# State steps and group norm of a unit placed beside the solve of the next unit

### Which function is being tuned?

```python
# per head (64 x 64 state S), over the tokens of a sequence
def _wkv_step(S, inp):
    r, w, k, v, kk, a = inp
    sa = jnp.einsum('bhvk,bhk->bhv', S, kk)
    S = (S * w[:, :, None, :] - sa[..., None] * (kk * a)[:, :, None, :]
         + v[..., None] * k[:, :, None, :])
    o = jnp.einsum('bhvk,bhk->bhv', S, r)
    return S, o
...
    mean = jnp.mean(o, axis=-1, keepdims=True)
    var = jnp.mean(jnp.square(o - mean), axis=-1, keepdims=True)
    o = (o - mean) * lax.rsqrt(var + GN_EPS) * ln_g + ln_b        # group norm of each head
    o = o + jnp.sum(r * k * r_k, axis=-1, keepdims=True) * v
...
    y_conv = B * conv3(C * h) * silu(g_conv)
    y_rwkv = y_rwkv * silu(g_rwkv)
    y_mem  = _mem_attention(q_mem, mem_k, mem_v) * silu(g_mem)
    merged = sum_i sigmoid(m_i) * (y_i @ w_branch[i])
    return x + merged @ w_out, ...
```

### What does the change do?

The ring has six buffers instead of seven. Stages and state steps stand further apart, and the state steps (20.6 and later) lie in the round after the solve, beside the solve of the next unit. The dense places are spread evenly over the round; `behind`, which moved evictions of dense work away from those of the solve, is gone. The solve keeps PSUM banks 4 and 5, the state steps have bank 3 (U, and M in its upper half) and bank 7 (O), the group norm bank 6. The tiles which cross from solve to state steps are doubled (`tok`, `SBK`, `XZY`, `WT`), R and `kn2` have three copies, while A, `BTt`, `KTt`, `VTt` and `EB` have one. The product that was kept in `LV` is computed beside Y and evicted together with it into a fourth part of `XZY`.

```diff
-NS = 7
+NS = 6
...
 def stage_at(k):
-    return 3.4 + 1.25 * k
+    return 4.2 + 2.1 * k
...
 def chain_at(c):
-    return 11.8 + 1.8 * c
+    return 20.6 + 3.7 * c
...
-LN_AT = 12.5
-OPEN = sorted([1.25, 1.3, 3.15, 3.2]
-              + [stage_at(k) + z for k, n in enumerate((2, 2, 1, 1, 0, 1)) for z in (0.95, 0.97)[:n]] + [11.0, 11.1, 11.2]
-              + [chain_at(c) + z for c in range(4) for z in (0.25, 0.45, 0.95, 1.3)])
+LN_AT = 19.4
+OPEN = [round(0.3 + 0.66 * q, 2) for q in range(30)]
+SPARE = [z for q, z in enumerate(OPEN) if q % 6 != 3]
...
-def behind(z):
-
-    s = round_of(z)
-    for lo, hi in [(1.35, 2.31)] + [(stage_at(k) + 0.9, stage_at(k) + 1.36) for k in range(1, 6)] + [(chain_at(c) + 1.35, chain_at(c + 1) + 0.31) for c in range(3)]:
-        if lo <= z - s < hi:
-            return s + hi
-    return z
...
     def merge_r(self, p):
-        ready = UNITS[LAST[p]].at + 20.0 + 18.0 if p < NP - 1 else T_END + 18.0
+        ready = UNITS[LAST[p]].at + 42.0
...
     def scan_head(u):
...
-        for h in range(2):
-            yield 2.3 + 0.7 * h
+        for h in (1, 0):
+            yield 2.3 if h else 3.3
             E.wait_ge(S["dve_sc"], (g, "sk", h))
             for G in range(nG):
                 for x in range(2):
-                    ins = mm(SH[h][HS(x), G * 64:G * 64 + 64], K.SBK[HS(x), h, G, 0:64], K.i64b[HS(x), :])
+                    o = SH[h][HS(x), G * 128:G * 128 + 128]
+                    mm(o[:, 0:64], XZY[HS(x), 2 * h + G, 0:64], K.i64b[HS(x), :])
+                    ins = mm(o[:, 64:128], SBK[HS(x), h, G, 64:128], tok[HS(x), G, 3, HS(h)])
             ins.then_inc(S["pe_sc"].up((g, "y", h)), 1)
...
     def scan(u):
...
+            open_(C[:, G * 128:G * 128 + 128], K.WT[par][:, G, :, :].rearrange("p x t -> p (x t)"), M0[:, :], False, True).then_inc(
+                S["pe_sc"].up((g, "U", c)), 1)
             if c > 0:
-                E.wait_ge(S["dve_sc"], (g, "m0", c - 1))
...
+                E.wait_ge(S["pe_sc"], (g, "O", c - 1))
+            for h in range(2):
+                mm(O[HS(h), cc], tok[HS(x), G, 3, HS(h)], SBK[HS(x), h, G, 128:192], True, False)
+            mm(O[:, cc], M0[:, :], R[:, cc], False, False)
+            yield chain_at(c) + 1.85
             E.wait_ge(S["dve_sc"], (g, "u", c))
             for h in range(2):
-                ins = mm(MB[c % 2][HS(h), cc], K.tok[rows, G, 1, HS(h)], K.U[rows, G, HS(h)], False, True)
+                mm(Mo[HS(h), :], tok[rows, G, 2, HS(h)], tok[rows, G, 3, HS(h)], True, False)
+            for h in range(2):
+                ins = mm(Mo[HS(h), :], tok[rows, G, 1, HS(h)], K.U[rows, G, HS(h)], False, True)
             ins.then_inc(S["pe_sc"].up((g, "M", c)), 1)
             for h in range(2):
-                ins = mm(O[HS(h), cc], K.U[HS(x), G, HS(h)], K.SBK[HS(x), h, G, 64:128], False, True)
+                ins = mm(O[HS(h), cc], K.U[HS(x), G, HS(h)], SBK[HS(x), h, G, 0:64], False, True)
             ins.then_inc(S["pe_sc"].up((g, "O", c)), 1)
-            if c < 3:
-                early(c + 1)
...
     def post(u):
         g, n = u.g, u.n
-        O = ps[7]
-        yield 3.85
+        O = ps[6]
+        yield 16.7
...
-        K.EB = [sb(f"EB{q}", (128, 2, 129)) for q in range(2)]
+        K.EB = sb("EB", (128, 2, 129))
+        K.ee = sb("ee", (128, 3, 2))
...
-        K.AR = [sb(f"AR{q}", (128, 2, 256), BF16) for q in range(2)]
-        K.BTt = [bf(f"BTt{q}", 256) for q in range(2)]
-        K.KTt = [bf(f"KTt{q}", 256) for q in range(2)]
-        K.VTt = [bf(f"VTt{q}", 256) for q in range(2)]
-        K.tok = sb("tok", (128, 2, 4, 128), BF16)
-        K.SBK = sb("SBK", (128, 2, 2, 256), BF16)
-        K.XZY = sb("XZY", (128, 4, 192), BF16)
-        K.LV = sb("LV", (128, 4, 64), BF16)
-        K.WT = sb("WT", (128, 2, 2, 64), BF16)
+        K.AR = sb("AR", (128, 4, 256), BF16)
+        K.BTt, K.KTt, K.VTt = (bf(nm, 256) for nm in ("BTt", "KTt", "VTt"))
+        K.tok = [sb(f"tok{q}", (128, 2, 4, 128), BF16) for q in range(2)]
+        K.SBK = [sb(f"SBK{q}", (128, 2, 2, 192), BF16) for q in range(2)]
+        K.XZY = [sb(f"XZY{q}", (128, 4, 256), BF16) for q in range(2)]
+        K.WT = [sb(f"WT{q}", (128, 2, 2, 64), BF16) for q in range(2)]
```

More of the change, by code:

```diff
@@ L340, in __init__ @@
         self.xuse, self.xload, self.wuse, self.side = [], {}, {}, []
-        self.states = [(u.at + 17.6 + 0.8 * q, u.g, q) for u in UNITS if u.sample for q in range(4)]
+        self.states = [(u.at + 37.0 + 0.8 * q, u.g, q) for u in UNITS if u.sample for q in range(4)]
         self.places = open_places()
@@ L605 @@
 PLAN = Plan()
-T_FIN = max(T_END, PLAN.end(("cv", NP - 1, 7, "B")) - 14.0)
+T_FIN = max(T_END + 1.6, PLAN.end(("cv", NP - 1, 7, "B")) - 14.0)
 def taps_at(p, j):
@@ L613, in taps_at @@
         return z + 0.75, z + 0.95
-    z = next_free(behind(PLAN.end(("cv", p, j, "C")) + 0.15) + 0.5)
+    z = next_free(PLAN.end(("cv", p, j, "C")) + 0.15 + 0.5)
     return z, next_free(z + 0.1)
 def den_at(p, h):
-    return behind(PLAN.end(("mm", p, h, "den")) + 0.15)
+    return PLAN.end(("mm", p, h, "den")) + 0.15
 def in_order(streams):
@@ L1002, in scan_head @@
         if g >= 1:
[L1003 removed]
             E.wait_ge(S["act_sc"], (g - 1, "wt", 1))
[L1005 removed]
+        T0 = SH[0][:, :].bitcast(BF16)
         for G in range(nG):
[L1007 removed]
+            for q, src in enumerate((AR[:, 0, :], K.BTt, K.KTt, K.VTt)):
                 ins = tr(T0[:, G * 512 + q * 128:G * 512 + (q + 1) * 128], src[:, G * 128:(G + 1) * 128], K.identb[:])
         ins.then_inc(S["pe_sc"].up((g, "tr")), 1)
[L1010 to L1019 removed]
+        for h in (1, 0):
+            if h == 0:
+                yield 1.1
+                E.wait_ge(S["act_sc"], (g, "tok"))
+            for G in range(nG):
+                for x in range(2):
+                    o, rhs = SH[h][HS(x), G * 256:G * 256 + 256], AR[HS(h), 0:u.tri + 2:u.tri + 1, CH(G, x)]
+                    mm(o[:, 0:128], K.BTt[HS(h), CH(G, x)], rhs)
+                    ins = mm(o[:, 128:256], K.KTt[HS(h), CH(G, x)], rhs)
+            ins.then_inc(S["pe_sc"].up((g, "s2", h)), 1)
+        for h in (1, 0):
+            yield 2.3 if h else 3.3
             E.wait_ge(S["dve_sc"], (g, "sk", h))
@@ L1068, in scan @@
         g, par, j = u.g, u.par, u.j
-        AR, M0 = K.AR[par], K.M0[j % 2]
-        S0, MB, O = ps[3], (ps[6], ps[5]), ps[7]
+        R, M0, SBK, XZY, tok = K.AR[:, 1 + u.tri, :], K.M0[j % 2], K.SBK[par], K.XZY[par], K.tok[par]
+        C, O = ps[3], ps[7]
         open_ = E.mm_open
         yield from scan_head(u)
[L1073 to L1099, removed]
         for c in range(4):
@@ L1102, in scan @@
             cc = slice(c * 64, c * 64 + 64)
+            rows = slice(0, 64) if x == 0 else slice(0, 128)
+            Mo = C[:, 256 + c * 64:320 + c * 64]
             yield chain_at(c)
@@ L1114, in scan @@
-            rows = slice(0, 64) if x == 0 else slice(0, 128)
-            yield chain_at(c) + 0.7
+                if g >= 1:
+                    E.wait_ge(S["dve_sc"], (g - 1, "end"))
+                    E.wait_ge(S["dve_po"], (g - 1, "ot"))
+                if u.first:
+                    E.wait_ge(S["act_sc"], (g, "m0"))
+            elif c == 2:
+                E.wait_ge(S["dve_sc"], (g, "ns", 0))
+            else:
+                E.wait_ge(S["dve_sc"], (g, "m0", c - 1))
+            for h in range(2):
+                open_(C[HS(x), G * 128 + 64 * h:G * 128 + 64 * h + 64], XZY[HS(x), 2 * h + G, 64:128], XZY[HS(x), 2 * h + G, 192:256],
+                      h == 0, False)
@@ L1122, in scan @@
             ins.then_inc(S["pe_sc"].up((g, "O", c)), 1)
-            if c < 3:
-                early(c + 1)
     def scan_sample(u):
         g, par, j = u.g, u.par, u.j
-        AR = K.AR[par]
-        S0, S1, S2, S3, O = ps[3:8]
-        yield -1.0
+        R, SBK, XZY, tok, WT = K.AR[:, 1 + u.tri, :], K.SBK[par], K.XZY[par], K.tok[par], K.WT[par]
+        C, O = ps[3], ps[7]
+        yield from scan_head(u)
+        yield 15.6
         E.wait_ge(S["sin"], ("in", j))
-        E.wait_ge(S["dve_sc"], (g - 1, "end"))
@@ L1133, in scan_sample @@
         for half in range(2):
+            if half == 0:
+                E.wait_ge(S["dve_sc"], (g - 1, "end"))
+            else:
+                yield 16.2
+                E.wait_ge(S["dve_po"], (g - 1, "ot"))
             for bb in range(8):
-                ins = tr(ps[4 + half][:, bb * 64:(bb + 1) * 64], K.Sin[0:64, 8 * half + bb, :], K.ident[0:64, 0:64])
+                ins = tr((C, O)[half][:, bb * 64:(bb + 1) * 64], K.Sin[0:64, 8 * half + bb, :], K.ident[0:64, 0:64])
             ins.then_inc(S["pe_sc"].up((g, "st", half)), 1)
-        yield -0.5
@@ L1138, in scan_sample @@
[L1138 to L1141, removed]
+        yield 21.5
+        E.wait_ge(S["dve_sc"], (g, "ms", 0))
+        for x in range(2):
+            if x == 1:
+                E.wait_ge(S["pe_sc"], (g, "Uu"))
             for h in range(2):
```

(123 more changed lines are left out.)

246 lines of the change are left out of this document (95 added, 151 removed).

### What did one profiled run look like?

The page is one execution under the profiler, slowest core; times in us unless marked ns, Lnnn a source line. Parts: engine busy times, 40 slices in busy tenths (PEclk is TensorE's granted clock), DMA queues, the critical chain, the costliest instruction groups (busy, mean ns, idle before and its releaser), DMA issues.

```text
span 2264.1 us, 56869 instructions; the slowest of 8 cores (2251.3 to 2264.2 us)
## 1 busy us (share of the span) xinstructions
PE 1926.3 (85%) x21771; PEld 1104.5 (49%) x21771; DVE 1394.4 (62%) x3839; ACT 1223.1 (54%) x3103; POOL 824.0 (36%) x1626
## 2 busy tenths in 40 slices
PE   2897888789998997799888888788988898889986
PEld 1464444565544463345444454444444555445554
DVE  2664666555667665566666575665666766655654
ACT  3454555675555555566545555555555556545551
POOL 1342333443344432343343332243343342444421
PEclk8998999768999998899999998898998899989998
DMA  8368345995555547445453647444644545554463
GB/s 168 57 119 155 60 62 91 152 152 86 94 89 91 85 76 160 65 78 83 78 94 65 131 78 141 78 72 74 111 70 74 105 78 95 96 98 79 76 101 103
DMA packets 100019, 216.19 MB, mean 95 GB/s; under 512 B 43145, under 2 KB 45346, under 8 KB 99718
## 3 DMA queue, kind: packets, MB, share of 16 engines
q0 software_dynamic: 50320, 168.05, 45.6%
q1 hardware_dynamic: 49430, 44.49, 8.5%
HBM read 364.69 MB, written 15.86 MB: 168 GB/s over the span
## 4 chain that ended last, share of the span: by engine, by line
PE 63%; ACT 11%; DVE 10%; issue 7%; DMA 5%; POOL 4%; DVEq 0%; SPq 0%; ACTq 0%; POOLq 0%
PE ps L189 58%; PE ps L195 4%; DVE s_dense L215 2%; ACT L198 2%; ACT s_dense L198 2%; ACT s_XZY L201 1%; ACT s_R L198 1%; PE ps L192 1%; DVE s_xt L215 1%; ACT s_WT L201 1%; DMA s_dense<-rdd 1%; DMA mv<-s_dense 1%; DVE s_XZY L212 1%; ACT s_xnb L198 1%; DMA s_ring<-wall 1%
## 5 line engine op out<-in xcount | busy, mean ns | idle before, releaser
L189 PE MATMUL ps<-s_xnT,s_ring 128*128 128x256 bf16 (+1 forms) x4384 | 935.1, 351 | 34.7 <-DVE s_dense L215 21.7
L189 PEld LDWEIGHTS ps<-s_xnT,s_ring 128*128 128x128 bf16 x4384 | 390.0, 103 | 256.4 <-issue 54.5
L201 ACT CAST s_XZY<-ps 128x256 bf16<-128x256 f32 (+2 forms) x816 | 255.9, 335 | 258.6 <-PE ps L189 257.2
L231 POOL DMA_DIRECT2D s_ring<-wall x288 | 166.3, 578 | 582.7 <-PE ps L189 558.4
L212 DVE TENSOR_TENSOR s_XZY<-ps,s_XZY 128x128 bf16<-128x128 f32 (+1 forms) x672 | 175.2, 284 | 146.5 <-ACT s_XZY L201 113.1
L189 PE MATMUL ps<-s_XZY 64*64 64x64 bf16 (+1 forms) x4704 | 185.2, 210 | 86.6 <-DVE s_XZY L212 44.8
L198 ACT ACT_TABLE_LOAD x147 | 188.6, 1283 | 118.0 <-PE ps L189 94.0
L189 PEld LDWEIGHTS ps<-s_XZY 64*64 64x64 bf16 x4704 | 130.2, 111 | 214.7 <-DVE s_XZY L212 145.6
L198 ACT ACTIVATE s_dense<-ps 128x512 f32<-128x512 f32 (+3 forms) x208 | 116.5, 565 | 133.6 <-PE ps L189 119.4
L215 DVE SCALAR_TENSOR_TENSOR s_dense<-s_dense,ps 128x512 f32<-128x512 f32 (+1 forms) x168 | 109.9, 654 | 120.6 <-ACT s_dense L198 79.7
L212 DVE TENSOR_TENSOR s_U<-ps,s_kn 64x128 bf16<-64x128 f32 x256 | 73.6, 287 | 163.7 <-PE ps L192 161.5
(11 more groups left out here) (257 smaller groups left out, 4239.3 us busy)
## 6 DMA issues: line engine op xcount, KB each, us to landing
s_ring<-wall POOLq DMA_DIRECT2D x288, 512.0 KB, 6.0
s_xt<-xall SPq DMA_DIRECT2D x34, 512.0 KB, 9.4
y<-s_xt SPq DMA_DIRECT2D x17, 512.0 KB, 3.9
s_R<-ck POOLq DMA_DIRECT2D x16, 512.0 KB, 8.2
s_R<-cv POOLq DMA_DIRECT2D x8, 512.0 KB, 9.5
s_dense<-cv POOLq DMA_DIRECT2D x8, 512.0 KB, 10.4
s_dense<-rdd SPq DMA_DIRECT2D x16, 256.0 KB, 6.9
s_R<-swkv SPq DMA_DIRECT2D x16, 256.0 KB, 5.6
```

The lines of the kernel that those rows point to most:

```text
L189: return self.put(self.e.matmul(out, lhsT, rhs, start=start, stop=stop))
L201: return self.put(self.e.copy(out=out, in_=in_))
L231: return self.e.dma_start(out=out, in_=in_)
```

### How fast was the old version?

| | |
|---|---|
| median of three runs | 2272.17 us |
| the profiled execution's own time | 2265.32 us |
| its span on the slowest core | 2264.2 us (the cores: 2251.3 to 2264.2) |
| mean granted TensorE clock of the cores | 0.921 to 0.928 |
| TensorE busy | 1926.3 us, 85% of the span, 21771 matmuls |
| VectorE busy | 1394.4 us, 62% |
| ScalarE busy | 1223.1 us, 54% |
| GpSimd busy | 824.0 us, 36% |
| chain of work that ended last | TensorE 63%, ScalarE 11%, VectorE 10% |
| DMA | 216.19 MB, mean 95 GB/s |

### Faster or slower?

Run time went up by 3.6%.

| | before | after |
|---|---|---|
| median | 2272.17 us (2263.09 to 2273.89, 3 runs) | 2351.15 us (2347.59 to 2354.11, 4 runs) |
| ratio to before, by the means | | 1.0358, 95% interval 1.032 to 1.0396 |
| span of the profiled execution | 2264.2 us | 2346.5 us (cores: 2322.3 to 2346.5) |
| TensorE busy | 1926.3 us | 2045.8 us, the same 21771 matmuls |
| TensorE idle (span less busy) | 337.9 us | 300.7 us |

The change made the kernel 3.6% slower. Of the 82 us by which the span grew, TensorE's busy time grew by 119.5 us, and its idle time fell by 37 us. The page of the changed kernel: span, busy time, and the granted clock in 40 slices.

The account below looks back on a forecast made before the run. It took TensorE to set the time, with only its 338 us of idle time at stake. 2272 less 88 for waits, plus 5 for the last unit and 3 for the ring, gave 2192 us, range 2130 to 2275 us.

Parts of the forecast that it names:

- the number of matmuls stays: On TensorE, busy 1926.3 of 2264.1 us: the change removes no matmuls, so only the 338 us of idle time is at stake.
- 88 us of the 146.5 us of waits: TensorE's waits for doubling results, WT and U, 146.5 us together: some 60% would go, about 88 us.
- three dense pieces behind each stage are free cover: Solve stages 2.1 units apart, not 1.25: about three dense pieces behind each, half to one microsecond apiece, cover waits.
- denser work would not lower the clock: Granted clock was 0.98 at 90% busy TensorE, 0.90 at 85%: denser work alone shows no lower clock; nothing booked.
- the smaller ring costs little: Weight ring cut from seven buffers to six, with only 3.8 us of waits for weights before: 3 us allowed.
- The 5 us for the last unit: At the kernel's end, the last unit's state steps run after the last solve: an estimated 5 us more.
- The way to a slower kernel that was named: In-order queues, two recurrences sharing VectorE and ScalarE: 1 us lost in each of 72 units, 2352 us; slower 0.16.

### Why was the prediction wrong?

It forecast 2192 us, and 2351 us were measured. The main cause is that TensorE's busy time grew by 119.5 us (1926.3 to 2045.8) with the same 21771 matmuls, since the even spread of the dense work and the new order of the products made it change the tile shape of its array (64x64 or 128x128, for the most part) 3865 times, where it did so 2474 times before. A matmul of 512 columns was followed by the next after 216 ns, and after 309 ns where the shape changed, both at full clock: a switch costs some 93 ns. The 1391 switches more make 129 us at that price, and busy time, with that at half clock counted by half, grew by 127 us. Idle time fell by only 37 us of the 88 that were forecast, since new waits came.

The changed kernel took 79 us more than the kernel before. What edits of it took off:

- With the two 64x64 products of each state step that open bank O moved next to the other two, which takes out 512 switches and moves no other link, it took about 2315 us, 47 over the kernel before: 61 us less busy time, 31 us more idle time. This is the run that shows that switches cost time, and not busy time alone.
- With one group of score products one dense piece later it took 2307.8 us, 41 over the kernel before: the idle time fell by 36 us, and the switches nearly stayed (3814).
- With both, and with the dense places in pairs, it had 2541 switches and took 2266.2 us, the time of the kernel before (2266.9). Busy time came back to that of before with the number of switches (1916 and 1925 us). The time mostly did so by the other two edits, which took off 32 and 38 us by themselves; for the pairs 5 to 10 us are left, an estimate, as the two edits weren't run without the pairs.

And the kernel before with nothing but the dense places spread evenly took 2354.3 us, 3.9% more, with 86 us more of busy time and 10 us less of idle time. So this part alone is enough to lose as much as the whole change did, with no second recurrence beside the first. Its 486 switches more account for some 45 of the 86 us; about 25 us come from a lower clock, and some 16 us stay open.

The steps of the prediction, one by one:

- That the number of matmuls stays, so that only idle time is at stake, with busy time put at no change: this is the step that failed. The number stayed; the time that TensorE takes for the same matmuls grew by 119.5 us, as it depends on what stands beside each. It could have been read from the timeline of the kernel before, where four dense matmuls in a row took 0.97 us until the next group and two before a 64x64 group 0.53.
- That 88 us of the 146.5 us of waits for the results of the solve's doubling stages (`XZY`), WT and U would go: 90.0 us went, 56.5 are left. The size was right, but not what it is worth. New waits came: 54.5 us for the eviction of the transposed inputs (`tok`), as the second half's score products write the bank that the transposes used, with only two dense pieces between; 12.3 us for the masks of the score products (`SBK`, 0.6 before); 14.1 us for WT at the next unit's transposes. The wait for the state before a state step went from 18.0 to 24.5 us. With these score products one dense piece later, and their masks with them, the wait for `tok` was 12.0 us: about 40 us of the loss came from this wait.
- That three dense pieces behind each stage are free cover: they aren't. Each piece between two groups of 64x64 products costs two switches. Taking 491 switches out by putting the two halves of a stage together brought busy time down by 47 us at full clock and gave back 30 us as idle time; the kernel took 2343.4 us, 3 us nearer to the kernel before. In the run with pairs the wait for the doubling results was 76.8 us, against 40.8 with the even spread. Cover and switches are traded one for the other.
- That denser work would not lower the clock: the cores' mean was 0.928 to 0.943, and 0.921 to 0.928 before. Right for this change, but not for every kernel here: with the even spread put into the kernel before, the mean was 0.907 to 0.920.
- That the smaller ring costs little: the wait for weights rose from 3.8 to 6.6 us. The 5 us for the last unit weren't measured by themselves.
- The way to a slower kernel that was named had nearly the time (2352 us), by luck. It took the two recurrences to hold each other up in the queues, with more idle time; idle time fell. Only the waits for `tok`, `SBK` and WT come near that kind.

A smaller part of the busy time is a loss of overlap in the score products. The 16 of a unit took 0.36 us until the next group; now they are two groups of 8, each on one half of the rows, and each takes 0.34 to 0.35. That is about 0.34 us more in each of 64 units, 22 us, of which the change back to the dense shape is some 6 (64 times 94 ns); the estimate is 16 us of lost overlap. As the switches already make 129 us of a growth of 127, other terms of about that size must go the other way; they weren't told apart. The groups of equal score products, two of before and two of after:

```profile
1006.90 0.24 PE L189 MATMUL ps<-s_AR,s_KTt 64*64 64x128 bf16 x4
1006.95 0.24 PE L189 MATMUL ps<-s_AR,s_BTt 64*64 64x128 bf16 x4
...
1000.32 0.22 PE L189 MATMUL ps<-s_AR,s_KTt 64*64 64x128 bf16 x2
1000.37 0.22 PE L189 MATMUL ps<-s_AR,s_BTt 64*64 64x128 bf16 x2
```

Where the two halves of the rows took turns, four products began within each 55 ns or so; on one half alone two did.

The Trainium skill, "TensorE: Matmul & The Clock Gate", section "The mechanism", says that a weight load overlaps matmuls in flight only where it is in another row group. The trace of the kernel before doesn't bear that out. Every matmul has a weight load of its own, and four dense matmuls of 512 columns that use all rows (from 1013.60 to 1014.57) had all their loads in the first 0.55 us, beside them:

```profile
1013.60 0.55 PEld L189 LDWEIGHTS ps<-s_yM,s_ring 128*128 128x128 bf16 x4
```

They followed each other after 216 ns all the same. So the rule doesn't explain the score products; what they lost is that products on the two halves of the rows ran side by side.

What stays open is why busy time at full clock, taken over whole kernels, moved by 126 ns for each switch when the even spread went into the kernel before, and by 95 to 105 ns in the single edits of the changed kernel, and why the clock was lower in that run.

### What carries over to other kernels?

Before spreading large matmuls between small tiled ones, count the changes of tile shape on TensorE's queue, and price them from the timeline: the same matmuls aren't the same busy time. Put products of different shapes that stand in one step in order of shape first: that was the regrouping that paid here (61 us of busy time for 31 us of idle time). Joining the halves of a stage, or the dense pieces into pairs, took out as many switches or more and gave most of it back as idle time, so set the price of two switches against the latency that a piece between two links covers. When two stages are given separate buffers, look for the bank that two groups of one stage still share: here it made a wait of 54.5 us, where the doubled tiles and the new places had taken away 90, and moving one group by one dense piece took off 38 us.

### What did the runs show of the hardware that was not expected?

- A change between tile shapes cost 93 ns behind 512 columns (216 to 309 ns) and 94 ns behind 128 columns (55 to 149 ns) at full clock. On the way out of a 64x64 group a 128x128 matmul began 148 ns after the last product of 128 columns. At half clock the 512 columns went from 426 to 564 ns, 138 ns more.
- Products of 64x64 with 128 columns began four in 55 ns where the two halves of the rows took turns, and two in 55 ns on one half alone.
- The kernel before with dense places spread evenly was at half clock for 402 us in the median core, against 346 us without that edit, though TensorE was busy for a like share of the span (86% and 85%). In the changed kernel, at 87%, it was 325 us.
